# Output projection: another order for its beginning, and x's first rows into two other tables

**Profiler page.** One profiled execution on the slowest core, in us unless ns is written; L12 is line 12 of the kernel. 1 busy time (PEld: TensorE's weight loads), 2 busy tenths in 40 slices (PEclk: granted clock), 3 DMA queues, 4 the chain that ended last, 5 costly groups with the idle time before them and its releaser, 6 DMA issues.

```text
span 1823.9 us, 41903 instructions
## 1 busy us (share of the span) xinstructions
PE 1739.7 (95%) x14517; PEld 1625.1 (89%) x14517; DVE 867.0 (48%) x1124; ACT 689.5 (38%) x1298; POOL 1149.1 (63%) x990
## 2 busy tenths in 40 slices
PE   5999999999999998999899889999999999999798
PEld 2999999999999997999799879888898888888798
DVE  4324214313323116453648955766657566666500
ACT  3333333333334444444444333333333343434333
POOL 1566666666667774777466756665666656665575
PEclk9999999999999999999899989999999999999899
DMA  8587888878874445565465666877677676775453
GB/s 252 161 260 261 264 258 253 260 256 268 268 251 155 150 158 189 191 221 168 137 198 172 194 186 209 249 222 241 215 233 223 202 255 215 251 219 189 142 169 101
DMA packets 274614, 385.92 MB, mean 212 GB/s; under 512 B 18727, under 2 KB 210620, under 8 KB 273980
## 3 DMA queue, kind: packets, MB, share of 16 engines
q1 hardware_dynamic: 269370, 375.53, 64.9%
q10 hardware_dynamic: 5156, 9.39, 1.5%
HBM read 375.46 MB, written 25.90 MB: 220 GB/s over the span
## 4 chain that ended last, share of the span: by engine, by line
PE 75%; issue 11%; POOL 11%; DVE 2%; DMA 0%; ACT 0%; POOLq 0%; SPq 0%; DVEq 0%; ACTq 0%
PE ps L675 67%; POOL w_lo L610 11%; PE ps L679 7%; DVE big L1169 1%; DVE big L1162 0%; DMA big<-in_x_sample 0%; DVE hn_lo L1149 0%; DVE big L1264 0%; POOLq L609 0%; DVE big L1176 0%; DVE big L1265 0%; POOLq L621 0%; ACT big L1664 0%; ACT big L1665 0%; POOL w_hi L616 0%
## 5 line engine op out<-in xcount | busy, mean ns | idle before, releaser
L610 POOL TENSOR_TENSOR w_lo<-wring,w_hi 128x512 fp32r<-128x512 f32 x672 | 912.6, 1364 | 431.2 <-ACT w_hi L1575 366.3
L675 PE MATMUL ps<-hn_hi,w_hi 128*128 128x320 f32 x2960 | 948.1, 320 | 34.9 <-DVE hn_lo L1149 16.7
L675 PE MATMUL ps<-hn_lo,w_hi 128*128 128x320 f32 x2960 | 921.4, 311 | 0.0
L675 PE MATMUL ps<-hn_hi,w_lo 128*128 128x320 f32 x2960 | 921.1, 311 | 0.0
L675 PEld LDWEIGHTS ps<-hn_hi,w_hi 128*128 128x128 f32 x2960 | 561.0, 190 | 63.4 <-issue 50.7
L675 PEld LDWEIGHTS ps<-hn_lo,w_hi 128*128 128x128 f32 x2960 | 561.9, 190 | 1.7 <-issue 0.2
L675 PEld LDWEIGHTS ps<-hn_hi,w_lo 128*128 128x128 f32 x2960 | 561.1, 190 | 0.7
L1575 ACT CAST w_hi<-wring 128x512 fp32r<-128x512 f32 x480 | 295.6, 620 | 542.5 <-PE ps L675 530.8
L616 POOL TENSOR_SCALAR w_hi<-wring 128x512 fp32r<-128x512 f32 x128 | 84.4, 659 | 138.8 <-PE ps L675 82.6
L675 PE MATMUL ps<-big 128*32 128x512 f32 (+7 forms) x1216 | 137.0, 372 | 16.7 <-POOL big L638 10.7
L318 ACT COPY big<-ps 128x512 f32<-128x512 f32 x160 | 86.9, 590 | 160.4 <-PE ps L679 159.1
(11 more groups left out here) (158 smaller groups left out, 1277.3 us busy)
## 6 DMA issues: line engine op xcount, KB each, us to landing
wring<-in_w_in_a SPq DMA_DIRECT2D x128, 512.0 KB, 5.5
big<-in_cache_kv SPq DMA_DIRECT2D x128, 512.0 KB, 5.5
wring<-in_cache_kv SPq DMA_DIRECT2D x192, 256.0 KB, 3.9
wring<-in_w_qz SPq DMA_DIRECT2D x128, 256.0 KB, 3.9
wring<-in_w_kv SPq DMA_DIRECT2D x48, 512.0 KB, 3.5
wring<-in_w_out_a SPq DMA_DIRECT2D x32, 512.0 KB, 3.2
wring<-in_w_qz SPq DMA_DIRECT2D x32, 512.0 KB, 3.9
wring<-in_state_win SPq DMA_DIRECT2D x64, 256.0 KB, 3.9
```

The costliest lines, as they stand in the source:

```text
L610: nc.gpsimd.tensor_tensor(w_lo[:, h], raw, as_f32(w_hi[:, h]), ALU.subtract).then_inc(split_out, 1)
L675: return nc.tensor.matmul(out, lhsT, rhs, start=start, stop=stop, **kw)
```

**Old kernel.**

- time, median of 3: 1824.98 us (1822.34 to 1827.28)
- span of the profiled execution: 1823.9 us
- TensorE (PE) busy: 1739.7 us, 95%
- GpSimd (POOL) busy: 1149.1 us, 63%
- VectorE (DVE) busy: 867.0 us, 48%
- ScalarE (ACT) busy: 689.5 us, 38%
- DMA, mean: 212 GB/s

**Computes.**

```python
def nsa_out(x, o3, zg, w_out):
    B, T = x.shape[:2]
    o = (o3.reshape(B, T, N_BRANCH, N_HEADS, HEAD_DIM) * zg).sum(axis=2)
    return x + o.reshape(B, T, N_HEADS * HEAD_DIM) @ w_out
```

**Patch.** Units 0 and 1 are interleaved by quarters (2 granules) instead of halves. Rows 0 to 3 of `x1` are loaded into the tables `kcT` and `vcN` once the last sample has been staged; the load of the other rows stands behind the sixth weight load, ahead of which it stood by two. On VectorE the sample gates of heads 0 to 4 come ahead of piece 1's prompt remainder and of the branch-0 gates of heads 4 to 14, and piece 6's remainders come behind the last softmax denominator. On ScalarE the casts of weights stand between those of the pieces.

```diff
-        OUT_ORDER = [(0, 0), (1, 0), (0, 1), (1, 1)] + [(u, half) for u in range(2, 8) for half in range(2)]
+        OUT_ORDER = [(u, q) for q in range(4) for u in range(2)] + [(u, q) for u in range(2, 8) for q in range(4)]
+        x_first = [a[:].rearrange("p b c -> p (b c)")[:, 0:2 * NT].rearrange("p (k t) -> p k t", t=NT) for a in (kcT, vcN)]
...
+            for n in range(32):
+                out_load(n)
+                if n == 3:
+                    sp.wait_ge(st_sample, 3 * B)
+                    for u in range(2):
+                        sp.dma_start(x_first[u], x1[:, 2 * u:2 * u + 2]).then_inc(x1_back, 16)
+                if n == 5:
                     sp.wait_ge(m_free, B * NMU + 1)
                     sp.wait_ge(s_free, B * NSU + 1)
                     sp.dma_start(xT[:, 4:KT], x1[:, 4:KT]).then_inc(x1_back, 16)
-                if first and n == 3:
-                    sp.wait_ge(ots_out, 3)
-                    sp.dma_start(xT[:, 0:4], x1[:, 0:4]).then_inc(x1_back, 16)
...
-            for n, (u, half) in enumerate(OUT_ORDER):
-                if half == 0 and u >= 2:
+            def quarter(n):
+
+                u, q = OUT_ORDER[n]
+                for g in range(GPS):
+                    split_wait(G_OUT + n * GPS + g)
+                    if u == 0:
+                        pe.wait_ge(hn_out, PIECES * (GATED - 1) + GPS * q + g + 1)
+                    for t in range(2):
+                        for k in range(GK):
+                            kt = (q * GPS + g) * GK + k
+                            last = products(ps[:, 2 * (u % 2) + t, 0:NT], granule(n * GPS + g, k, slice(t * P, (t + 1) * P)),
+                                            (hn_hi[:, kt, :], hn_lo[:, kt, :]), kt == 0, kt == KT - 1)
+                    last.then_inc(w_used, 1)
+
+            for n, (u, q) in enumerate(OUT_ORDER):
+                if u >= 2 and q == 0:
                     pe.wait_ge(x2_out, u - 1)
-                if n == 3:
+                quarter(n)
+                if u == 2 and q == 0:
                     pe.wait_ge(ots_out, 3)
-                half_unit(G_OUT + n * HALF, 2 * (u % 2), half, GATED if u == 0 else 0,
-                          (lambda: turn(u - 1)) if n == 4 or half == 0 and u > 2 else (lambda: turn(0)) if n == 3 else None)
+                    turn(0)
+                if u == 2 and q == 1:
+                    turn(1)
+                if u > 2 and q == 0:
+                    turn(u - 1)
...
-            for heads in groups[:2]:
-                gate(0, heads)
+            gate(0, groups[0])
             rest_prompt(0)
-            rest_prompt(1)
             dve.wait_ge(os_full, 1)
             gates(1, groups[0])
             rest_sample(0)
+            rest_prompt(1)
             rest_sample(1)
+            gate(0, groups[1])
             gates(2, groups[1])
-            for q in range(2, 7):
+            for q in range(2, 6):
                 rest_prompt(q)
                 rest_sample(q)
             gate_denominator(B - 1, 2)
+            rest_prompt(6)
+            rest_sample(6)
             win_end(B - 1)
...
             lead_sample(0)
             lead_sample(1)
+            lead_out(HS, HS + 2)
             act.wait_ge(ots_out, 2)
-            for q in range(2, 7):
-                if q >= HS:
-                    lead_prompt(q)
+            lead_sample(2)
+            lead_sample(3)
+            for q in range(4, 7):
+                lead_out(q + 2, q + 3)
+                lead_prompt(q)
                 lead_sample(q)
-            lead_out(HS, 12)
+            lead_out(9, 14)
             act.wait_ge(ots_out, 3)
```

More of the change, by code:

```diff
@@ L554, in _, with out_load @@
             main_step(B - 1, False)
-            def out_load(i, n, first):
-                x1 = x1_dram.rearrange("p (k t) -> p k t", k=KT)
-                if first and n == 2:
+            def out_load(n):
+                if n == 0:
+                    sp.wait_ge(split_out, G_OUT + WS * GPS)
+                elif n == 1:
+                    sp.wait_ge(t_full, (B - 1) * NTU + NTU - 1)
+                elif n >= WS:
+                    sp.wait_ge(split_out, G_OUT + GPS * (n + 1))
+                u, q = OUT_ORDER[n]
+                sp.dma_start(slot[n % WS], w_out_b[0, q * D // 4:(q + 1) * D // 4, u * UNIT:(u + 1) * UNIT]
+                             .rearrange("(k p) c -> p k c", p=P)).then_inc(w_full[n % WS], 16)
+            x1 = x1_dram.rearrange("p (k t) -> p k t", k=KT)
+            for n in range(32):
[5 more added lines that the diff above has]
+                if n == 5:
                     sp.wait_ge(m_free, B * NMU + 1)
@@ L1550, in _ @@
             rest_sample(7)
-            dve.wait_ge(x1_back, 32)
+            dve.wait_ge(x1_back, 48)
             for u in range(8):
-                dve.wait_ge(w_used, HS + G_OUT + HALF * (3 if u == 0 else 2 * u + 2))
+                dve.wait_ge(w_used, HS + G_OUT + (14 if u == 0 else 2 * HALF * (u + 1)))
                 if u >= 2:
                     dve.wait_ge(y_full, u - 1)
-                v.tensor_tensor(xst[u % 2], xT[:, 2 * u:2 * u + 2, :], ps[:, 2 * (u % 2):2 * (u % 2) + 2, 0:NT], ALU.add).then_inc(x2_out, 1)
+                v.tensor_tensor(xst[u % 2], xT[:, 2 * u:2 * u + 2, :] if u >= 2 else x_first[u], ps[:, 2 * (u % 2):2 * (u % 2) + 2, 0:NT], ALU.add).then_inc(x2_out, 1)
         @block.scalar
@@ L1821, in _ @@
             lead_sample(7)
-            done = 12
+            done = 14
             for n in range(8):
```

**Estimate beforehand.** TensorE was taken as the output projection's limit once fed, with the last piece limiting the gain. Gains of 2.5, 4.2, 1 and 0.9 us less 2.3 gave about 6.3 us: 1818.7 us, range 1814.5 to 1823.5.

**Effect.** About level: a run takes 0.17% less time than it did.

The changed kernel takes 1821.99 us (median of 20 runs, 1817.26 to 1827.95), the kernel before 1824.90 us (20 runs, 1821.06 to 1828.19). The ratio is 0.9983, 95% interval 0.9975 to 0.9992: faster by about 3 us, 0.17%. The profiled execution of the changed kernel is the one of 1827.95 us, the longest of the 20, with a span of 1826.1 us; so its pauses are compared here, not its span.

A forecast was written before the change was run, and what follows sets the result against it.

The forecast's parts named there:

- faster by over 0.3%: Whole kernel: the changed kernel beats the one before by more than 0.3%; chance 0.58.
- The pause ahead of granule 12 (4.16 us) goes, and about 1 us of clock: Output projection, first two units: weights no longer queue behind x's waiting load; 4.2 us gained, plus about 1 us of clock.
- The later units are unchanged: Output projection after the first two units: the change makes no difference there; no gain or loss counted.
- The first pause shrinks by 2.5 us: Before TensorE's first multiplication, 6.45 us pause: VectorE starts sample gates when transposes end, about 1684.5 instead of 1687.08; 2.5 us.
- Piece 7 comes about 2 us later and TensorE waits some 3 us for it: Last piece: two ScalarE casts ahead of pieces 4 and 5 delay it to near 1715.9; 2.3 us given back.
- the strongest way to lose: ScalarE's casts, tied to TensorE's progress, delay VectorE's chain by 10 us and with it piece 7; about 1828 us.
- The weight wait of 0.9 us between the first half units goes: Output projection, between the first half units: TensorE's wait for weights disappears; 0.9 us gained.
- The earlier gates and the order around them: VectorE's sample gates moved ahead, ScalarE's casts reordered: 2.5 us gained at the first pause, 2.3 given back at piece 7.
- The clock: TensorE's clock in the output projection, partly lost behind pauses: about 1 us gained.

**Why the prediction was half right.**

Forecast were 1818.7 us and a gain of 6.3 us; measured were 1821.99 us and 2.9 us. The time lies within the forecast range of 1814.5 to 1823.5 us, but less than half of the gain came, and the outcome called likeliest, faster by over 0.3%, did not: the range was wide enough to hold two terms that failed.

The main cause of the gain is the load of x: weights no longer wait behind it. With the loads alone changed the kernel took 1818.63 us against 1825.1, with the loads alone put back 1829.66. The gain stayed small mainly because the change made a new pause of 2.19 us at granule 19 (the fourth of unit 2), with half clock behind it. That is shown with the order of VectorE and ScalarE put back: there the one number of ScalarE's program that removes the pause took the kernel from 1822.52 to 1816.77 us. In the changed kernel itself the same edit gave 1820.64 us; those 1.4 us are not clear of noise, so how the missing gain is shared out there stays open. The sizes fit, though: the loads alone gave 6.5 us, 3.6 more than the whole change, and the pause and the clock missing in its stretch come to about 3.9 us in the trace (2.19 us, and 0.19 of 8.76 us).

- **The pause ahead of granule 12 (4.16 us) goes, and about 1 us of clock.** The pause went. Before, the transfer of x that waits for the last gates was issued at 1712.21 and the next weights right behind it; ScalarE waited 5.0 us for them (SyncE, then ScalarE, in the timeline of the kernel before):

```profile
1712.60 2.64 SPq L574 DMA_DIRECT2D wring<-in_w_out_b  x4
```

```profile
1718.04 1.14 ACT L1797 CAST w_hi<-wring 128x512 fp32r<-128x512 f32 x2 [5.00 <-DMA wring<-in_w_out_b]
```

  With the loads alone changed no pause stood there and the clock stayed full; that run gained 6.5 us. With the loads put back into the changed kernel it took 1829.66 us, slower than before.

- **"The later units are unchanged."** This step failed, for unit 2. Unit 0's output is turned (transposed by TensorE) after granule 17 in the new order, and was turned after granule 13 before. ScalarE still stopped after its cast of granule 18 to wait for that turn. In the timeline of the changed kernel (ScalarE, then GpSimd):

```profile
1731.52 0.59 ACT L1853 COPY big<-ps 128x512 f32<-128x512 f32 x1 [5.26 <-PE ps L679]
...
1733.42 1.14 ACT L1817 CAST w_hi<-wring 128x512 fp32r<-128x512 f32 x2 [1.05 <-PE ps L675]
1734.11 4.96 POOL L610 TENSOR_TENSOR w_lo<-wring,w_hi 128x512 fp32r<-128x512 f32 x4 [6.47 <-ACT w_hi L1817]
```

  ScalarE stood idle 5.26 us for the turned output, copied it out, and cast granule 19 only at 1733.42, when TensorE had finished granule 18 (1733.24). GpSimd had waited 6.47 us for that cast. TensorE stood still 2.19 us. With the limit three granules further the pause was gone; with VectorE's and ScalarE's order put back as well, that one number took the kernel from 1822.52 to 1816.77 us (on two chips; the kernel before took 1825.1 us on both). From the turn of unit 2's own output on, the step held: 76.2 us to the end before, 76.1 after.

- **The first pause shrinks by 2.5 us.** It shrank by 1.53 us, from 6.45 to 4.92. VectorE did come to the sample gates earlier, 1.97 us after the transposes began instead of 4.62. But its operations now ran while GpSimd split weights: the first sample remainder took 0.83 us instead of 0.28.

- **Piece 7 comes about 2 us later and TensorE waits some 3 us for it, 2.3 us more than before.** The wait was 2.78 us, 1.8 us more. The size was near, the reason was not. I put the delay down to ScalarE's casts, which wait for TensorE; VectorE's waits for them came to 2.2 us in all, against 1.2 before. Piece 7 was 4.0 us later, counted from the transposes, and not the 10 us that was named as the strongest way to lose. The sample remainders, 0.28 us each with the order of before, took 1.34 us in the median, for most of them ran against GpSimd's remainders of the weights (GpSimd, then VectorE, in the timeline of the changed kernel):

```profile
1700.67 1.39 POOL L610 TENSOR_TENSOR w_lo<-wring,w_hi 128x512 fp32r<-128x512 f32 x1 [0.52 <-ACT w_hi L1817]
1702.38 1.59 POOL L610 TENSOR_TENSOR w_lo<-wring,w_hi 128x512 fp32r<-128x512 f32 x1 [0.31 <-ACT w_hi L1817]
```

```profile
1700.83 1.38 DVE L1548 TENSOR_TENSOR hn_lo<-big,hn_hi 128x128 fp32r<-128x128 f32 x1
...
1702.74 1.38 DVE L1548 TENSOR_TENSOR hn_lo<-big,hn_hi 128x128 fp32r<-128x128 f32 x1
```

  GpSimd ends at 1702.06 and 1703.97 (start plus duration), VectorE at 1702.21 and 1704.12, 0.15 us behind it both times: the small operation is held until GpSimd's is done. Before, GpSimd was idle for 7.94 us, in which VectorE did pieces 2 to 5, since it waited for ScalarE's casts (in the timeline of the kernel before):

```profile
1697.64 12.90 POOL L610 TENSOR_TENSOR w_lo<-wring,w_hi 128x512 fp32r<-128x512 f32 x8 [7.94 <-ACT w_hi L1797]
```

  The new order of the casts put it to work in just that stretch. The Trainium skill (SBUF — State Buffer, Who interferes with whom) says that a VectorE instruction with two SBUF inputs contends with a GpSimd instruction that reads SBUF, and that the later one is blocked in full. The trace agrees, with 1.38 us for an operation of 0.28 us.

  With VectorE's and ScalarE's order put back the sample remainders took 0.28 us again and piece 7 came 31.1 us after the start of the transposes, as before. In the changed kernel the eight sample remainders took 8.2 us and not 2.3; of this, part came back, as VectorE's six operations at the end of the last window, which ran while GpSimd was at work before and took 7.3 us, now found it idle and took 2.7. One of them, before and then after:

```profile
1706.30 1.38 DVE L1334 TENSOR_TENSOR big<-big 128x128 f32<-128x128 f32 x1
```

```profile
1715.63 0.28 DVE L1352 TENSOR_TENSOR big<-big 128x128 f32<-128x128 f32 x1
```

- **The weight wait of 0.9 us between the first half units goes.** It went: the changed kernel has no pause between 1691.60 and 1717.48.

- **The earlier gates and the order around them.** In the forecast they brought 2.5 us at the first pause and gave 2.3 back at piece 7; in the traces it was 1.53 and 1.82. They are worth nothing here: with VectorE's and ScalarE's order put back the kernel took 1822.52 us, with it 1821.99, ratios 0.9985 and 0.9983. With the casts further ahead the order put back was even lower, 1816.77 against 1820.64 us, but those two intervals overlap (0.9943 to 0.9971 and 0.9962 to 0.9984), and in their traces the stretch from the start of the transposes to the end is equally long, 134.8 and 134.7 us; whether the new order costs is left open.

- **The clock.** The forecast counted a gain of about 1 us. This step failed too, as far as the traces show it. In them the stretches at part clock behind the pauses cost, by their length times the clock that was missing, 3.3 us before (0.84 over 9.57 us and 0.91 over 19.86) and 6.4 us after (0.64 over 8.40, 0.87 over 12.98, 0.81 over 8.76, the last with its pause): three pauses of 4.92, 2.78 and 2.19 us each took the clock down, where before two of 6.45 and 4.16 us had. This stands for one execution of each, and the one of the changed kernel is its longest: the 3.1 us lost eat the 2.6 us of pauses saved, and from the start of the transposes to the end it took 141.4 us, as the kernel before did. With ScalarE's limit three granules further that stretch took 134.7 us in its trace, and about 1.6 us of the difference is clock behind the first pause, where the two programs do not differ (0.64 over 8.40 us against 0.85 over 9.17 us).

**What to carry to other kernels.**

Look at what a queue holds behind a transfer that waits: the moved loads of x alone gave 6.5 us, and no run here shows a gain from the reordering of engines. When a piece of work is moved on one engine, move the limits on the others that were counted against its old place; here one number held ScalarE at a turn that now came four granules later. And an idle stretch of GpSimd may be what lets VectorE run at its speed: before filling it, see what VectorE does there and with which operands.

**What the runs showed of the hardware.**

Short pauses cost more than their length. The pause of 2.19 us at granule 19 was followed by part clock in all three traces that have it (0.81 over 8.76 us in the changed kernel, 0.87 over 13.01 us with x's loads put back in it, 0.86 over 12.03 us with VectorE's and ScalarE's order put back in it; each stretch holds the pause itself), while one of 2.06 us, for piece 7 in the changed kernel with ScalarE's limit three granules further, was followed by full clock over 19.30 us. Nor does the same pause cost the same: behind 4.92 us TensorE had 0.64 over 8.40 us in the changed kernel and 0.85 over 9.17 us with that limit further, where nothing differs up to that point. In 2 us windows of the traces before and after the clock stood at 0.50 or 0.51 and at 1.00, which is 1.2 or 2.4 GHz, and at values between only where it changed. The Trainium skill (TensorE: Matmul & The Clock Gate, What's actually happening) says that the gate follows how busy TensorE has been of late and has two levels; these rows agree on the levels and on the half clock behind pauses. Over the 20 executions of the changed kernel the mean granted clock was 0.988 in the fastest (1817.26 us) and 0.984 in the longest (1827.95 us). So the executions of one program spread over more (10.7 us) than any gain measured here, and small differences rest on the intervals and not on a span.
